# Condition chunks of MLP 1 in other chunks, and another order of DVE and ScalarE at the border behind it

### What is the reference?

```python
def squared_relu_mlp(x, w_up, w_down):
    return jnp.square(jax.nn.relu(x @ w_up)) @ w_down
...
    h = layer_norm(DN_ALPHA * h + mix, ln_mix_g[i], ln_mix_b[i])
    h = layer_norm(DN_ALPHA * h + squared_relu_mlp(h, mlp_w_up[i], mlp_w_down[i]), ln_mlp_g[i], ln_mlp_b[i])
...
    proj = x @ w_in                                  # gla_mixer, layer 1
...
    mod = cond @ w_ada[l] + b_ada[l]                 # cond = silu(c), one row
    sh1, sc1, g1, sh2, sc2, g2 = jnp.split(mod, 6, axis=-1)
```

### What does the change do?

```diff
-ADA = {0: [(0, 0, 0), (1, 1, 2), (1, 0, 1), (1, 0, 1), (1, 0, 1), (1, 0, 1), (1, 0, 1), (1, 0, 1)],
+ADA = {0: [(0, 0, 0), (1, 0, 1), (1, 0, 1), (1, 0, 1), (1, 0, 1), (1, 0, 1), (1, 1, 1), (1, 1, 1)],
...
 # ACT
-            def cross(x_key, gain, shift, n_groups):
+            def cross(x_key, gain, shift, n_groups, roots=False):
                 cur.take(high, n_groups + 1)
                 cur.take(high, 0)
                 ada_copy()
+                if roots:
+                    roots_next("roots " + x_key)
                 def row(t):
+                    if roots:
+                        ln_root(x_key, t)
...
                 half(x_key, 1, gain, shift)
+                if roots:
+                    w.wait_ge(*s_step.at("epsilon"))
+                    act.activation(root[:, 9:10], epsilon[:, 0:1], ACT.Exp).then_inc(*s_act.up("exps " + x_key))
...
-            cross("x2", LNC["fg", 0], LNC["fb", 0], 3)
+            cross("x2", LNC["fg", 0], LNC["fb", 0], 3, True)
...
 # DVE
-            def cross(row_key, x_key, n_groups, evict, amid=None):
-                cur.take(low, n_groups + 1)
+            def cross(row_key, x_key, n_groups, evict, before=None):
+                cur.take(low, 1 if before else n_groups + 1)
                 cur.take(low, 0)
...
                 def scale(t):
-                    row_scale(x_key, t)
+                    if before:
+                        dve.bn_aggr(mv[:, t, :], stats[:, t, :, :].rearrange("p a b -> p (a b)")).then_inc(*s_row.up((x_key, "mv", t)))
+                        w.wait_ge(*s_row.now())
+                        refined(ln_rs[:, t:t + 1], mv[:, t, 1:2], 1.0, 1e-5, 36 + t, (x_key, "rs", t), s_act.at((x_key, "rt", t)))
+                    else:
+                        row_scale(x_key, t)
...
+                if before:
+                    before()
                 for t in range(T - 1):
                     column(t, 0)
                     column(t, 1)
+                    if before:
+                        w.wait_ge(*s_row.now())
                     scale(t)
-                    if amid and t == 0:
-                        amid()
                     ada_sum()
+                    if before:
+                        cur.make(low)
```

More of the change, by code:

```diff
@@ L1586, in rms_sum, with ln_root @@
                                scale=1.0 / D).then_inc(*s_act.up((key, "rt", t)))
-            def ln_root(t):
-                w.wait_ge(*s_row.at(("x4", "mv", t)))
-                act.activation(root[:, 4 + t:5 + t], mv[:, t, 1:2], ACT.Sqrt, bias=epsilon[:, 1:2]).then_inc(*s_act.up(("x4", "rt", t)))
+            def ln_root(x_key, t):
+                w.wait_ge(*s_row.at((x_key, "mv", t)))
+                act.activation(root[:, 4 + t:5 + t], mv[:, t, 1:2], ACT.Sqrt, bias=epsilon[:, 1:2]).then_inc(*s_act.up((x_key, "rt", t)))
             def roots_next(key):
@@ L1901, in scalar_program @@
             for t in range(2):
-                ln_root(t)
+                ln_root("x4", t)
                 rms_sum("m2", t, xn(t), "x4")
@@ L1906, in scalar_program @@
                     rms_row("m2", 1, xn)
-            ln_root(2)
+            ln_root("x4", 2)
             half("x4", 0, CS1, SH1, range(4))
@@ L1911, in scalar_program @@
             rms_row("m2", 2, xn)
-            ln_root(3)
+            ln_root("x4", 3)
             half("x4", 2, CS1, SH1, range(4))
```

### What did one profiled run look like?

One profiled execution on the slowest core, in us unless ns is written; L12 is line 12 of the kernel. 1 busy time (PEld: TensorE's weight loads), 2 busy tenths in 40 slices (PEclk: granted clock), 3 DMA queues, 4 the chain that ended last, 5 costly groups with the idle time before them and its releaser, 6 DMA issues.

```text
span 1823.6 us, 22777 instructions
## 1 busy us (share of the span) xinstructions
PE 1783.1 (98%) x8948; PEld 1453.9 (80%) x8948; DVE 1283.1 (70%) x2089; ACT 857.0 (47%) x1332; POOL 254.1 (14%) x188
## 2 busy tenths in 40 slices
PE   9999999899999999999999999999999999999998
PEld 7775788788887888878888888778756898888886
DVE  4897566878878587567777776877767645564774
ACT  4548452544543543454444454465565453332333
POOL 0241101112220054000111111000022001110101
PEclk9999999999999999999999999999999999999999
DMA  6221405444444121231534333332201422422331
GB/s 216 65 75 31 157 24 197 173 161 139 139 140 162 48 69 47 70 105 62 200 120 139 116 116 116 94 95 93 70 25 37 149 81 69 139 70 70 110 121 47
DMA packets 120059, 189.35 MB, mean 104 GB/s; under 512 B 7800, under 2 KB 72536, under 8 KB 116880
## 3 DMA queue, kind: packets, MB, share of 16 engines
q1 hardware_dynamic: 118416, 182.81, 30.4%
q0 software_dynamic: 1392, 4.82, 0.8%
q10 hardware_dynamic: 144, 0.26, 0.0%
HBM read 185.72 MB, written 2.16 MB: 103 GB/s over the span
## 4 chain that ended last, share of the span: by engine, by line
PE 80%; DVE 11%; ACT 4%; issue 2%; DMA 2%; DVEq 0%; SPq 0%; ACTq 0%
PE bank L765 10%; PE bank L766 10%; PE bank L767 10%; PE bank L960 6%; PE bank L961 6%; PE bank L962 6%; PE bank L739 3%; PE bank L741 3%; PE bank L740 3%; PE bank L1049 2%; PE bank L1033 2%; PE bank L1024 2%; DVE gb L2718 2%; PE bank L862 2%; PE bank L864 1%
## 5 line engine op out<-in xcount | busy, mean ns | idle before, releaser
L2245 DVE TENSOR_TENSOR wl<-raw,wh 128x2048 fp32r<-128x2048 f32 (+2 forms) x164 | 360.5, 2201 | 123.8 <-ACT wh L1487 123.6
L1487 ACT ACTIVATE wh<-raw 128x2048 fp32r<-128x2048 f32 x169 | 308.8, 1837 | 254.6 <-PE bank L962 74.7
L765 PE MATMUL bank<-xh,wh 128*128 128x512 f32 (+1 forms) x872 | 339.9, 390 | 2.3 <-DVE wl L2245 2.3
L767 PE MATMUL bank<-xl,wh 128*128 128x512 f32 (+1 forms) x872 | 339.3, 389 | 0.0
L766 PE MATMUL bank<-xh,wl 128*128 128x512 f32 (+1 forms) x872 | 339.3, 389 | 0.0
L765 PEld LDWEIGHTS bank<-xh,wh 128*128 128x128 f32 (+1 forms) x872 | 163.3, 187 | 37.6 <-DVE wl L2245 2.7
L767 PEld LDWEIGHTS bank<-xl,wh 128*128 128x128 f32 (+1 forms) x872 | 163.3, 187 | 34.6
L766 PEld LDWEIGHTS bank<-xh,wl 128*128 128x128 f32 (+1 forms) x872 | 163.3, 187 | 33.9
L960 PE MATMUL bank<-wh,uh 128*128 128x512 f32 x432 | 169.8, 393 | 3.4 <-DVE h L2460 3.4
L961 PE MATMUL bank<-wl,uh 128*128 128x512 f32 x432 | 169.1, 392 | 0.0
L962 PE MATMUL bank<-wh,ul 128*128 128x512 f32 x432 | 169.0, 391 | 0.0
(11 more groups left out here) (410 smaller groups left out, 3436.3 us busy)
## 6 DMA issues: line engine op xcount, KB each, us to landing
raw<-in_mlp_w_up SPq DMA_DIRECT2D x32, 1024.0 KB, 6.0
raw<-in_mlp_w_down SPq DMA_DIRECT2D x32, 1024.0 KB, 5.0
raw<-in_w_ada SPq DMA_DIRECT2D x24, 1024.0 KB, 5.1
raw<-in_b_w_in SPq DMA_DIRECT2D x12, 1024.0 KB, 5.2
raw<-in_w_gate SPq DMA_DIRECT2D x11, 1024.0 KB, 5.3
raw<-in_w_up SPq DMA_DIRECT2D x11, 1024.0 KB, 5.3
raw<-in_w_down SPq DMA_DIRECT2D x11, 1024.0 KB, 5.0
raw<-in_w_in SPq DMA_DIRECT2D x10, 1024.0 KB, 5.1
```

The lines of the kernel that those rows point to most:

```text
L765: pe.matmul(o, H[:, k, c], xh[:, k, :], start=k == 0, stop=False)
L767: step = pe.matmul(o, H[:, k, c], xl[:, k, :], start=False, stop=k == 7)
L1487: act.activation(slots[slot_of[i]][0][:, 0:n], raw_of(i)[:, 0:n], ACT.Copy).then_inc(*s_high.up(i))
L2245: dve.tensor_tensor(L[:, 0:n], raw_of(i)[:, 0:n], H[:, 0:n].bitcast(F), ALU.subtract).then_inc(*s_low.up(i))
```

### What were the times without the change?

| | |
|---|---|
| median of 3 runs | 1824.33 us (1824.27 to 1825.34) |
| the profiled execution, its own time | 1825.48 us |
| its span, first to last instruction | 1823.6 us |
| busy share: PE, DVE, ACT, POOL | 98%, 70%, 47%, 14% |
| matmuls | 8948 |
| granted TensorE clock, mean of the span | 0.997 |

### Faster or slower?

The kernel now needs 0.52% less time.

| | before | after |
|---|---|---|
| median, us | 1824.30 (1823.58 to 1825.34, 4 runs) | 1814.06 (1813.66 to 1816.27, 4 runs) |
| profiled execution, its span | 1825.48, 1823.6 | 1814.24, 1812.4 |
| ratio of after to before | | 0.9948, 95% interval 0.9935 to 0.9960 |

The change saves 10.2 us, 0.52%. The forecast was 1813.7, from 1812.4 to 1818.4.

What follows compares the result with a forecast made beforehand. PE, busy for 98% of the span, was taken to bound the kernel, so only its waits and slow stretches can be saved: 2.3 + 6.4 + 1.9 = 10.6 us, from 1824.33 to 1813.7, range 1812.4 to 1818.4.

Steps and rivals of the forecast that it cites:

- The three terms of the sum: Up-product wait in n = 2, 2.3 us; first fold's wait with its slow-clock tail, 6.4; border, 1.9.
- B: Rival: the load ring bites in n = 6 and 7, 0.5 to 2.9 us per fold; 1814.5 to 1818.4, chance 0.20.
- The cause in n = 2: Second up chunk's load waited for a condition pass's ring slot; freeing it removes both PE waits and slow tail, 8.7 us.
- rival D: First fold keeps its 6.4 us because Y's low half stays late, X and Z now coming late; 1820.1, chance 0.08.
- The chain in n = 7: X's load waits for a pass, Z's for the extra pass; Y's low half ends 550.2 to 552.5, costing 0.
- the likeliest case: All three PE waits go and nothing new comes: 1813.7 us, bounds 1812.8 to 1815.0, chance 0.61.
- the margin's path: Fold of n = 7: P1's additions on DVE could start up to 553.0 without holding PE, margin 0.5 to 2.8 us.
- The rule cited from the Trainium skill: Two-input DVE instruction and SBUF-reading GpSimd one contend, later blocked; a later DVE pass would cost 2.35, margin 1.0 larger.
- It costs nothing while that holds: n = 7's extra condition pass costs 0 while the fold's margin of 0.5 to 2.8 us stays above zero.
- rival E: Slower: folds of n = 6 and 7 each wait 3.4 or more with slow clock, lateness reaching border; 1826.5+, chance 0.05.
- The border's near tie: Next products behind the border could begin at 591.6 by PE, 591.1 by row 2; gain 1.9 us, bounds 0.9 to 1.9.
- The lower clock: Behind the first fold's wait of 3.4 us the granted clock is 0.50, costing 3.0 more, which goes with the wait.

Runs made afterwards that it cites:

- n1_211: Before with the condition-chunk table's n = 1 as (2, 1, 1) in place of (1, 1, 2), all four passes kept, old border; 1817.63 us.
- n1_202: Before with the condition-chunk table's n = 1 as (2, 0, 2) in place of (1, 1, 2), four passes kept; 1823.15 us.
- root_only: After with the border's low halves and last sums put back where before had them, ScalarE's root and the new table kept; 1818.29 us.
- ada_only: Before with only the new table of condition chunks, the border as in before; 1817.60 us.
- border_only: After with the old table of condition chunks, so only the border is changed against before; 1821.75 us.
- n7_four: After with n = 6 back at two condition chunks and n = 7 at four, (1, 2, 1); 1823.43 us.
- after_again: After unchanged, measured once more on another chip; 1813.91 us, ratio to before 0.9930 to 0.9960.

### Why was the prediction right, and where not?

**The three terms of the sum** measured 2.6, 6.4 and 1.8 for 2.3, 6.4 and 1.9. The first was low because I took the wait's own length from the earlier trace rows; from start to start it is 24.34 - 21.75. The working of the sum stands; the fold that it calls the sixth is that of n = 6, the fifth. Two bounds come from no term: 1812.8, since the sum already takes every part at its most, and B's lower end of 1814.5, which by its 0.5 would be 1814.2.

**The cause in n = 2** (one late up chunk, by a slot) holds: `n1_211` takes the slot away and leaves DVE's work, and PE has the whole gain between n = 1 and n = 7. "I take all, because in rows 4 the run hangs on one late chunk" was right, and the rival D, a late X and Z, did not show. That both waits go was not a matter of the 2.3 alone: `n1_202`, with the low half 1.5 sooner, kept the 3.3.

The load went another way than the one forecast, and that the numbers met is luck. In before's time, 0.9 behind after's, the slot came free at 294.4, not 296.85, and the load went out at 297.1, held behind another by SP's order. It was there for ACT's copy 7.8 after its issue (303.96 - 296.19), beyond the 6.7 that was taken as a bound. Neither cost anything, since DVE came to the chunk only at 311.62.

**The chain in n = 7** was forecast in before's time; after runs 9.9 ahead there (506.18 against 496.29 at the fold before). X loaded: 520.8 to 523.0 forecast, 522.5 measured (512.58 + 9.9). Z loaded: 535.2 to 537.4, and 536.9. Y's low half ended: 550.2 to 552.5, and 551.3. The landing of 5.0 was right (527.04 to 531.99, and 512.58 to ACT's copy at 517.59). So in after the likeliest case came, and B did not. With the same table a small B came in `root_only` and `ada_only`, where X took 6.6 and 6.1, near the 6.7 of the upper bound.

**The step that failed** in this part is the margin's path. For DVE's additions 0.5 to 2.8 was forecast, and after has 1.8. But ACT's operation on the banks of the last up product, which stands behind two copies of sums in ACT's list, was left out, and there after has 1.5, `ada_only` and `root_only` nothing.

The rule cited from the Trainium skill (SBUF — State Buffer, "Who interferes with whom") bore on it, but not as the prediction used it. In after the pass at 509.17 again took 3.38 beside GpSimd, roughly as by that rule and as in the earlier trace rows. In `ada_only` the pass at 510.40 did come behind GpSimd's operation and took 2.34, as by the rule; but the low half ahead of it had met that operation and took 3.43. The margin did not grow by 1.0: P1's additions began 1.4 later than in after (542.71 against 541.31).

**"It costs nothing while that holds"** left something out. No wait came in after's fold, but DVE came out of it 0.9 later against PE than in before (557.63 - 557.72 against 566.62 - 567.60). In `ada_only` it was 2.0, and with the old border the profiled execution lost 3.0 there. The prediction had such lateness going on into the border only in its rival E. The new border takes up both the old wait of 1.7 and this, so the forecast sum came out in after's stretches.

**The border's near tie** was right: PE's idle ahead of the next products is 0.27, and in the profiles every one of the three parts, taken away, makes DVE the later one or brings back the wait. The last sums, priced at 0, are so only in their new place; behind row 0 they cost 1.2.

**The lower clock**: counting 3.0 for the first fold fits the profiled execution, but not every execution has it, as `border_only` shows. The prediction took the 10.6 of one profile, 1.15 above the median, off the median itself; that the median gained 10.2 is close, and partly luck.

### What carries over to other kernels?

In a ring of load slots that mixes two kinds of chunks, look at what lies one ring's length ahead of each chunk that PE will need soon: a slow reader there makes the load late, and so does one that holds the load issued just ahead. Moving the reader to an earlier place can be worth as much as taking it out. Lateness that no wait shows may come out at the next boundary of the program. One profile shows one execution: look first where its time lies among the others, before its stretches are taken for the kernel's. For the margin of a step, follow every engine that stands between it and PE, also the one whose list only happens to hold the work in that order.

### What did the runs show of the hardware?

The granted clock fell to 0.50 for some 3 to 7 us in or behind waits of 2.9 (`ada_only`), 3.3 (`n1_202`), 3.4 (before) and 5.8 us (`n7_four`). Without a wait it fell in or behind the eight thin matmuls of L1158, in eight of the twelve profiles that have them in a row. But the same wait of 3.4 and the same thin matmuls left it at 1.00 in other executions (`border_only`, `after_again`). It fell behind the thin matmuls with a stall left in MLP 1 (`n1_202`) and without one (after), so it is not shown that taking the stalls out brings it there.

A low half of 128x2048 on DVE took 2.29 us, and 3.43 when a GpSimd operation had begun 0.01 ahead of it (`ada_only`); that operation, else 1.29, took 3.40 when DVE was 0.04 ahead (after).
